# Scatter factors two groups ahead, gates in eights, U tiles in pairs, one store less, dense blocks ended together

## What was changed

- The factors of groups 0 and 1 are built at the end of `phase(66)`; after that, a turn builds groups two further on than those that TensorE multiplies in it. `right` is built by VectorE where q % 4 == 1, else by ScalarE.
- The gates come from DRAM in loads of 8 tiles' worth (1 MB) into two tiles of their own; the U tiles come in pairs of 1 MB.
- The second half's `x1` is not written to DRAM.
- The dense blocks' moments are taken together, ScalarE normalises from PSUM, and VectorE multiplies and adds ln2's factors.

The diff; left out are the declarations of the new small tiles and semaphores, the index arithmetic of `tile_gates`, which follows from `GATES`, and ScalarE's call of `dense_std` and `dense_normal`:

```diff
@@ -109,7 +109,17 @@
 SPREADS = {67: range(0, 6), 68: range(6, 12), 69: range(12, 18), 70: range(18, 24), 71: range(24, 29),
            72: range(29, 32)}
 STAGE = 32
+GATES = 8
 NSTAGE = DT // STAGE
+
+
+def right_by(q):
+
+
+    vector = q % 4 == 1
+    return vector, (q + 3) // 4 if vector else q - (q + 2) // 4 + 1
+
+
 DENSE_AT = 73
 AHEAD = 3
 
@@ -264,12 +274,13 @@
         right = [nc.alloc_sbuf_tensor_at("right0", [P, SPREAD, P], F32, offset=gates_at),
                  over_w("right1", [P, SPREAD, P], 4 * D)]
         by_pick = over_w("by_pick", [P, DB, 3, P], 5 * D)
-        du = [over_w(f"du{i}", [P, KT, P], D * i) for i in range(4)]
+        du_pair = [over_w(f"du{i}", [P, 2, KT, P], 2 * D * i) for i in range(2)]
+        du = [t[:, i, :, :] for t in du_pair for i in range(2)]
         dg = [over_w(f"dg{i}", [P, DT], 4 * D + DT * i) for i in range(4)]
-        stage = [over_late(f"stage{i}", [P, NKEY // 4, STAGE, 4], NKEY * STAGE * i) for i in range(2)]
+        stage = [over_late(f"stage{i}", [P, NKEY // GATES, STAGE, GATES], NKEY * STAGE * i) for i in range(2)]
         dv = [over_late(f"dv{i}", [P, D], D * i) for i in range(4)]
         da = [t[:, i * DT:(i + 1) * DT] for t in (gg, rr) for i in range(2)]
-        dgt = [t[:, :].rearrange("p (t a) -> p t a", a=4) for t in (x1_next, x1_now)]
+        dgt = [over_late(f"dgt{i}", [P, DT, GATES], 4 * D + DT * GATES * i) for i in range(2)]
         dx = [over_w(f"dx{i}", [P, D], D * i) for i in range(DB)]
         ident = sb("ident", [P, P])
         ident_a = sb("ident_a", [P, P])
...
@@ -463,10 +477,10 @@
                     if h == 0:
                         eng.wait_ge(w_split, A3_SPLIT + 4 + j + 1)
                     eng.dma_start(w_slot[j], w_q[tile_of(h, j)]).then_inc(w_in[j], 16)
-                eng.wait_ge(x1_ready, BPH * (h + 1))
-                eng.dma_start(x1_d[h * HALF:(h + 1) * HALF, :].rearrange("(b p) d -> p b d", p=P),
-                              x1).then_inc(x1_stored, 16)
                 if h < NHALF - 1:
+                    eng.wait_ge(x1_ready, BPH * (h + 1))
+                    eng.dma_start(x1_d[h * HALF:(h + 1) * HALF, :].rearrange("(b p) d -> p b d", p=P),
+                                  x1).then_inc(x1_stored, 16)
                     load_ln(ln_gb, 0, ln_in)
                 with eng.Fori(1, QT // 4) as i4:
                     for j in range(4):
...
@@ -484,22 +498,23 @@
                               ).then_inc(g_written[k % 2], 16)
                 if k == 0:
                     eng.wait_ge(sc_mm, 2 * QT)
-                    for i in range(4):
-                        tile_u(i)
+                    for m in range(2):
+                        tiles_u(m)
             for k in range(2):
                 eng.wait_ge(g_written[k], 16 * NSTAGE // 2)
             for i in range(NKEY):
-                if i % 4 == 0:
-                    eng.wait_ge(*((da_ready, i - 4) if i >= 8 else (spread_mm, NSPREAD)))
-                    eng.dma_start(dgt[i // 4 % 2].rearrange("p (k t) a -> p k (t a)", k=NSTAGE),
-                                  g_d[:, :, i * STAGE:(i + 4) * STAGE].rearrange("k p n -> p k n")
-                                  ).then_inc(dgt_in[i // 4 % 2], 16)
+                if i % GATES == 0:
+                    if i >= 2 * GATES:
+                        eng.wait_ge(da_ready, i - GATES)
+                    eng.dma_start(dgt[i // GATES % 2][:, :, :].rearrange("p (k t) a -> p k (t a)", k=NSTAGE),
+                                  g_d[:, :, i * STAGE:(i + GATES) * STAGE].rearrange("k p n -> p k n")
+                                  ).then_inc(dgt_in[i // GATES % 2], 16)
                 if i >= 4:
                     eng.wait_ge(dv_mm, i - 3)
                 eng.dma_start(dv[i % 4][:, :], peer_v[i * P:(i + 1) * P, :]).then_inc(dv_in[i % 4], 16)
-                if i + 4 < NKEY:
+                if i % 2 and i + 4 < NKEY:
                     eng.wait_ge(du_mm, i + 1)
-                    tile_u(i + 4)
+                    tiles_u((i + 3) // 2)
             for k in range(DB):
                 eng.wait_ge(dfin, k + 1)
                 eng.dma_start(out[(NGB + k) * P:(NGB + k + 1) * P, :], dx[k][:, :]).then_inc(dstored, 16)
...
@@ -760,7 +781,7 @@
                                    bias=by_pick[:, blk, 1, t + k:t + k + 1])
                 eng.drain()
                 eng.activation(right[q % 2][:, :, :], right[q % 2][:, :, :], ACT.Relu, scale=-1.0, bias=ones[:, :]
-                               ).then_inc(right_ready[q % 2], 1)
+                               ).then_inc(right_by_scalar, 1)
 
             def spread_out(q):
 
@@ -770,7 +791,7 @@
                 eng.wait_ge(spread_mm, q + 1)
                 bank = 2 + 2 * (q % 3)
                 eng.activation(stage[k % 2][:, :, t:t + SPREAD, :].rearrange("p g t a -> p t g a"),
-                               ps[:, bank:bank + 2, :].rearrange("p b (t g a) -> p (b t) g a", g=NKEY // 4, a=4),
+                               ps[:, bank:bank + 2, :].rearrange("p b (t g a) -> p (b t) g a", g=NKEY // GATES, a=GATES),
                                ACT.Copy).then_inc(spread_ev, 1)
 
             def tile_gelu(i):
@@ -831,13 +852,13 @@
                         eng.activation(by_pick[:, blk, :, :], ps[:, 2 + blk, 0:3 * P].rearrange(
                             "p (j t) -> p j t", j=3), ACT.Copy).then_inc(pick_ev, 1)
                     eng.drain()
+                    for q in range(2):
+                        if not right_by(q)[0]:
+                            spread_right(q)
                 for q in SPREADS.get(H, ()):
-                    if q % 2 == 0:
-                        spread_right(q)
-                    if q:
-                        spread_out(q - 1)
-                    if q == NSPREAD - 1:
-                        spread_out(q)
+                    spread_out(q)
+                    if q + 2 < NSPREAD and not right_by(q + 2)[0]:
+                        spread_right(q + 2)
 
             for H in range(NH):
                 b, p = divmod(H, 2 * HEADS)
...
@@ -1101,14 +1123,15 @@
                 if q >= 3:
                     eng.wait_ge(spread_ev, q - 2)
                 eng.wait_ge(left_ready, q + 1)
-                eng.wait_ge(right_ready[q % 2], q // 2 + 1)
+                by_vector_too, made = right_by(q)
+                eng.wait_ge(right_by_vector if by_vector_too else right_by_scalar, made)
                 for k in range(SPREAD):
                     mm = eng.matmul(ps[:, 2 + 2 * (q % 3) + k // 4, (k % 4) * P:(k % 4 + 1) * P],
                                     right[q % 2][:, k, :], left[q % 2][:, k, :], start=True, stop=True)
                 mm.then_inc(spread_mm, 1)
 
             def dense_u(i):
-                eng.wait_ge(du_in[i % 4], 16 * (i // 4 + 1))
+                eng.wait_ge(du_in[i // 2 % 2], 16 * (i // 4 + 1))
                 if i == 2:
                     eng.wait_ge(out_ev, 1 + 5)
                 if i >= 4:
@@ -1126,7 +1149,10 @@
                         mm = eng.matmul(ps[:, 2 + 2 * blk + j, :], da[i % 4][:, blk * P:(blk + 1) * P],
                                         dv[i % 4][:, j * HALF:(j + 1) * HALF],
                                         start=False, stop=False, skip_group_check=True)
-                mm.then_inc(dv_mm, 1)
+                    if i == NKEY - 1:
+                        mm.then_inc(dv_last, 1)
+                if i < NKEY - 1:
+                    mm.then_inc(dv_mm, 1)
 
 
             a1_split()
@@ -1532,10 +1558,10 @@
                     eng.wait_ge(spread_mm, q - 1)
                 blk, t = divmod(q * SPREAD, P)
                 cube = [P, SPREAD, P]
-                if q % 2:
-                    eng.tensor_tensor(right[1][:, :, :], by_pick[:, blk, 1, t:t + SPREAD].unsqueeze(2).to_broadcast(cube),
+                if right_by(q)[0]:
+                    eng.tensor_tensor(right[q % 2][:, :, :], by_pick[:, blk, 1, t:t + SPREAD].unsqueeze(2).to_broadcast(cube),
                                       count[:, :].unsqueeze(1).to_broadcast(cube), ALU.is_equal
-                                      ).then_inc(right_ready[1], 1)
+                                      ).then_inc(right_by_vector, 1)
                 eng.tensor_tensor(left[q % 2][:, :, :], by_pick[:, blk, 0, t:t + SPREAD].unsqueeze(2).to_broadcast(cube),
                                   count[:, :].unsqueeze(1).to_broadcast(cube), ALU.is_equal)
                 eng.drain()
...
@@ -1623,17 +1649,33 @@
                 inverse_of(fin_std, b + 1)
                 normalise(rows[:, :], mv2[:, 0:1], rstd2[:, 0:1], ln2_gb).then_inc(fin, 1)
 
-            def finish_dense(k):
-
-                banks = [ps[:, 2 + 2 * k + j, :] for j in range(2)]
-                moments(banks, dfin_var)
-                inverse_of(dfin_std, k + 1)
-                for j in range(2):
-                    eng.scalar_tensor_tensor(out=dx[k][:, j * HALF:(j + 1) * HALF], in0=banks[j], scalar=mv2[:, 0:1],
```

(73 more changed lines are left out.)

## The program it belongs to

```python
q = (xt @ wq).reshape(t, PEER_HEADS, 2, D_HALF)
scores = jnp.einsum('thpd,hpnd->thpn', q, sub_keys)
s1, i1 = lax.top_k(scores[:, :, 0], TOPK)
s2, i2 = lax.top_k(scores[:, :, 1], TOPK)
cand_s = (s1[..., :, None] + s2[..., None, :]).reshape(t, PEER_HEADS, TOPK * TOPK)
...
top_s, pos = lax.top_k(cand_s, TOPK)
idx = jnp.take_along_axis(cand_i, pos, axis=-1)
gate = jax.nn.softmax(top_s, axis=-1)
...
h = jnp.einsum('thkd,td->thk', u_tab[ib], xb)
act = jax.nn.gelu(h) * gb
out = jnp.einsum('thk,thkd->td', act, v_tab[ib])
x = layer_norm(ALPHA * x + out, ln2_g, ln2_b)
```

## Baseline

| what | before |
|---|---|
| time, median of 3 runs (lowest to highest) | 3170.4 us (3164.44 to 3173.65) |
| profiled execution: its time, its span | 3167.0 us, 3165.3 us |
| mean granted TensorE clock | 0.952 |
| busy: PE, DVE, ACT, POOL | 2858.5, 2356.4, 787.8, 1832.2 us |
| 2000 to 2100 us: PE, DVE, ACT busy, clock | 74.36, 82.16, 44.94 us, 0.83 |
| 2100 to 2200 us: PE, DVE, ACT busy, clock | 75.04, 82.53, 52.14 us, 0.86 |
| 2200 to 2300 us: PE, DVE, ACT busy, clock | 86.38, 67.37, 34.05 us, 0.90 |
| 2300 to 2400 us: PE, DVE, ACT busy, clock | 100.00, 72.87, 8.71 us, 1.00 |
| `du` loads: count, size each, median to landing | 128, 512.0 KB, 11.9 us |
| `dv` loads: count, size each, median to landing | 128, 512.0 KB, 12.8 us |

### Profiler output for the unedited kernel

The page is one execution under the profiler, slowest core; times in us unless marked ns, Lnnn a source line. Parts: engine busy times, 40 slices in busy tenths (PEclk is TensorE's granted clock), DMA queues, the critical chain, the costliest instruction groups (busy, mean ns, idle before and its releaser), DMA issues.

```text
span 3165.3 us, 31866 instructions
## 1 busy us (share of the span) xinstructions
PE 2858.5 (90%) x8826; PEld 1627.8 (51%) x8826; DVE 2356.4 (74%) x4860; ACT 787.8 (25%) x1477; POOL 1832.2 (58%) x1595
## 2 busy tenths in 40 slices
PE   8999799897999889969599986777999999999997
PEld 7887544443443334424244432254566666666664
DVE  5655688867688787878878989878667666677766
ACT  4765121121332323321221211355300000010000
POOL 0000357777778777777777777765455454455442
PEclk9999899998999999989699998888999999999999
DMA  5223499999999999999999999998999999999996
GB/s 190 96 98 108 187 329 372 403 381 360 397 372 373 388 360 406 405 372 374 371 385 360 361 330 338 335 348 306 349 397 404 391 394 397 401 387 383 390 399 246
DMA packets 320096, 1079.42 MB, mean 341 GB/s; under 512 B 32320, under 2 KB 65088, under 8 KB 318912
## 3 DMA queue, kind: packets, MB, share of 16 engines
q0 software_dynamic: 221184, 805.40, 67.1%
q1 hardware_dynamic: 97456, 267.46, 22.3%
q10 hardware_dynamic: 1296, 4.72, 0.4%
HBM read 1052.29 MB, written 25.17 MB: 340 GB/s over the span
## 4 chain that ended last, share of the span: by engine, by line
PE 62%; DVE 22%; DMA 6%; issue 4%; DVEq 3%; POOL 2%; ACT 2%; ACTq 0%; SPq 0%; POOLq 0%
PE ps L1083 14%; PE ps L1117 14%; PE ps L1126 14%; DVE u_area L1557 8%; PE ps L879 7%; PE ps L888 7%; DMA v_rows<-peer_v_dram,id_now 3%; DVE acc L1582 2%; PE ps L982 2%; PE ps L903 1%; PE ps L1106 1%; DMA u_area<-peer_u_dram,id_now 1%; POOL v_rows L541 1%; DVEq L1565 1%; PE ps L948 1%
## 5 line engine op out<-in xcount | busy, mean ns | idle before, releaser
L541 POOL DMA_INDIRECT v_rows<-peer_v_dram,id_now x768 | 948.3, 1235 | 600.0 <-DVE acc L1582 284.5
L1083 PE MATMUL ps<-v_rows,diag 128*128 128x512 f32 x1912 | 909.6, 632 | 242.3 <-ACT diag L726 157.7
L531 POOL DMA_INDIRECT u_area<-peer_u_dram,id_now x768 | 853.6, 1112 | 283.6 <-issue 209.1
L1083 PEld LDWEIGHTS ps<-v_rows,diag 128*128 128x128 f32 x1912 | 379.5, 203 | 726.8 <-issue 548.2
L1557 DVE CUSTOM_DVE_ANT_0 u_area<-u_area,x_now 128x1024 f32<-128x1024 f32 x512 | 603.5, 1223 | 89.5 <-DMA u_area<-peer_u_dram,id_now 82.3
L1117 PE MATMUL ps<-v_area,du 128*128 128x256 f32 x2048 | 462.6, 379 | 0.0
L1117 PEld LDWEIGHTS ps<-v_area,du 128*128 128x128 f32 x2048 | 389.1, 190 | 106.7 <-issue 60.3
L1582 DVE SCALAR_TENSOR_TENSOR acc<-v_rows,wact,acc 128x1024 f32<-128x1024 f32 x286 | 367.2, 1284 | 30.7 <-DMA v_rows<-peer_v_dram,id_now 3.2
L1557 DVE CUSTOM_DVE_ANT_0 u_area<-u_area,x_area 128x1024 f32<-128x1024 f32 x256 | 306.3, 1220 | 6.8 <-DMA u_area<-peer_u_dram,id_now 1.7
L716 ACT ACTIVATE hact<-hdot 128x8 f32<-128x8 f32 x96 | 20.0, 209 | 1140.4 <-DVE hdot L1557 1140.4
L879 PE MATMUL ps<-x_area,w_area 128*128 128x512 f32 x640 | 279.9, 592 | 0.0
(11 more groups left out here) (220 smaller groups left out, 2962.5 us busy)
## 6 DMA issues: line engine op xcount, KB each, us to landing
du<-u_t_dram SPq DMA_DIRECT2D x128, 512.0 KB, 11.9
dv<-peer_v_dram SPq DMA_DIRECT2D x128, 512.0 KB, 12.8
w_area<-w_mix_dram SPq DMA_DIRECT2D x64, 512.0 KB, 6.5
w_area<-w_q_dram SPq DMA_DIRECT2D x32, 576.0 KB, 6.9
gate_scratch<-stage SPq DMA_DIRECT2D x8, 2048.0 KB, 10.1
u_area<-peer_u_dram,id_now POOLq DMA_INDIRECT x768, 8.0
v_rows<-peer_v_dram,id_now POOLq DMA_INDIRECT x768, 7.9
w_area<-w_gb_dram SPq DMA_DIRECT2D x16, 640.0 KB, 5.3
```

The lines of the kernel that those rows point to most:

```text
L531: eng.indirect_dma_start(u_ring[s], None, peer_u, bass.IndirectOffsetOnAxis(ap=id_now[:, H // 2 % 2, k:k + 1], axis=0)).then_inc(u_in[s], 16)
L541: eng.indirect_dma_start(v_ring[s], None, peer_v, bass.IndirectOffsetOnAxis(ap=id_now[:, H // 2 % 2, k:k + 1], axis=0)).then_inc(v_in[s], 16)
L1083: mm = eng.matmul(ps[:, j, :], diag[:, s, :], v_ring[s][:, j * HALF:(j + 1) * HALF], start=False, stop=False, skip_group_check=True)
```

## Forecast, written ahead of the run

TensorE was taken to set the end, its dense tiles waiting for the scatter. Entry 22, pace 20 and last half-head 3, less 1, gave 44 us more: 3214 us, range 3188 to 3245.

## Measured

The edit cost 1.2% of the run time.

| | before | after |
|---|---|---|
| time, median | 3172.03 us (3164.44 to 3176.48, 4 runs) | 3208.73 us (3203.47 to 3211.9, 4 runs) |
| ratio to before, 95% interval | | 1.0117 (1.0103 to 1.013) |
| span of the profiled execution | 3165.3 us | 3201.7 us |
| mean granted TensorE clock | 0.952 | 0.945 |
| busy: PE, DVE, ACT, POOL | 2858.5, 2356.4, 787.8, 1832.2 us | 2853.2, 2347.0, 818.3, 1816.8 us |

A forecast was written before the change was run, and what follows sets the result against it.

The forecast's parts named there:

- The two waits: In the scatter, VectorE waits for the picks at the entry (22 us) and for same-turn multiplies in five half-heads (20 us).
- the end moves with the first dense tile: Dense tiles, the last 860 us: TensorE works without a gap, so the end shifts as much as the first tile.
- The entry costs 22 us: Scatter entry: VectorE stands until the picks come, builds two groups, then selects and dots; the combine starts some 22 us later.
- Each turn loses 4 us, 20 in all: Scatter pace: each group waits for a multiply in its own phase; five half-heads lose about 4 us each, 20 together.
- A turn takes 29 us from the combine's start: VectorE's part of a scatter turn: combine, multiplies and last build add to 29 us, against 25.3 us before.
- The last half-head costs 3 us: End of the scatter: the last half-head loses about 3 us.
- The other parts are worth 1 us: Outside the scatter order: dropped store, dense blocks' end and gates in eights give little back; 1 us is subtracted.
- U pairs are only a risk: U loads: pairs get 17 us to land, where single tiles took 11.9; this adds risk only.
- The rival: Scatter: two ready groups remove VectorE's 6 us stalls from six half-heads, entry hidden; about 3135 us, chance of faster 0.08.

## Looking back

### Why the prediction was right

The main cause of the slower kernel is the order in which VectorE now builds the scatter factors. It made VectorE wait, in program order, for TensorE, twice over. This cost 21.4 us at the scatter's entry and 17.9 us over the five turns after it; the two spans differ by 36.4 us, as the changed kernel's trace was 5.5 us ahead when it came to the scatter. With the order and the split (who builds `right`) put back the kernel took 3170.13 us, 1.001 times the kernel before; with only the split put back it stayed at 3209.67 us.

The forecast was 3214 us, and 3208.73 was measured. The two waits had been forecast, and both were found. The total came close (44 us forecast, 36.7 measured) in part because errors in single terms went both ways, as the list shows.

- *TensorE's program is unchanged and its dense tiles run without a gap, so the end moves with the first dense tile.* It held. From the first `dense_v` to TensorE's end it took 869.4 us before and 870.9 us after.
- *The entry costs 22 us*, because the first two groups are built ahead of a selection and eight dots, while the picks that they need arrive only behind TensorE's combine. Measured 21.4 us: VectorE waited 15.92 us for the picks, and TensorE then 22.70 us for VectorE. With these two builds moved to the start of the next turn, that stretch went from 38.9 back to 17.2 us, and the kernel took 3193.46 us instead of 3208.73; but the builds lengthened that next turn by nearly 8 us, so the net worth of the placement is about 14 us in the scatter.
- *Each turn loses 4 us, 20 in all*, because every factor now waits for a multiply of the same turn, the last one included. Measured 17.9 us, 2.5 to 3.4 us in each of turns 67 to 70 and 5.9 us in turn 71. So the wait for the multiplies was there but cost about 3 us a turn, and the sum came near 20 only through turn 71. There a cause that the forecast had put at nothing came on top: ScalarE's longer work, about 2.8 us by the trace of the kernel in which VectorE built `right` of all odd groups again. The mechanism was shown by giving the factors a third buffer, so that each waits for one multiply less: the five turns fell from 205.5 to 185.3 us and the kernel took 3192.06 us.
- *A turn takes 29 us from the combine's start, with a first multiply of 3.74 us and a combine of 2.94 us behind it.* In turn 68 it took 27.5 us. Right behind the turn's slow combine the first multiply took 1.78 us (2.54 us in turn 67) and the next combine 1.72 us, together 3.2 us less. Two things were left out on the other side. Where ScalarE makes one `right` after another, its next copy comes 4.46 us after the last, not 3.5, and in turn 68 TensorE's last multiply ended 0.8 us later than at an even pace (in the whole scatter TensorE waited for `right` 8 times, 5.1 us in all). And the last group of turn 68 has its `right` from VectorE, so building it took 3.7 us and not 2.6. With VectorE building `right` of all odd groups again, the five turns took 202.2 us instead of 205.5, but the kernel's time did not fall (3209.67 against 3208.73 us).
- *The last half-head costs 3 us.* This term was too large: it measured 0.5 us (13.7 against 13.2).
- *The other parts are worth 1 us.* With them alone the kernel took 3170.13 us against 3167.43, 0 to 6 us slower; with them and the new split, in the old order, 3168.95 us, between 3 us faster and 4 us slower. A gain of 1 us was not seen, and it is too small for these intervals. At the end, VectorE finished 14.1 us after TensorE's last matmul where it had been 14.2: ScalarE took over the normalising, but VectorE has two passes a block as before, and its first one waits for ScalarE.
- *U pairs are only a risk.* The risk did not come true: the pairs landed in 8.7 us, and in the changed kernel TensorE never waited for one.
- The rival, that two groups in stock take VectorE's waits out and give about 3135 us, fails first on the number of buffers. With two, a factor can be built ahead only after the multiply that frees its buffer, and this multiply now belongs to the same turn. Stock was bought by waiting, and VectorE's waits for the multiplies rose from 31.1 to 63.7 us in the scatter. A third buffer did not make the rival true either: with it and the first two groups built in turn 67 the kernel took 3172.77 us, 1.0019 times the kernel before, and VectorE still waited 34.9 us. Whether a larger stock would gain was not tried.

The length of VectorE's builds is what the Trainium skill, "VectorE: DVE Perf Modes", section on the TRN2 errata, gives for an fp32 `tensor_tensor`: (N + 151)/0.96 ns, from which an estimate at N = 1024 is 1224 ns. The trace agrees, with 1.22 and 1.23 us for each.

The long gap at the entry also came with a lower clock. The granted clock was 0.60 on average in the 23 us in which TensorE had 0.66 us of work, and the combine behind them took 3.78 us where later ones take 1.72: the two levels of the clock are 1.2 and 2.4 GHz. The Trainium skill, "TensorE: Matmul & The Clock Gate", section "What's actually happening", says that the throttled state is the default and activity releases it, and the trace agrees, with that 0.60. This is a small part of the loss, because turns began with a slow combine before the change as well: at the entry it took 3.47 us before and 3.78 us after, in turn 68 it took 3.78 us before and 3.70 us after.

### What to carry to other kernels

Building ahead helps only where there is a buffer that is free before the consumer's work of this turn: with two buffers, "two ahead" turns the producer into the consumer's follower, and whatever comes next in the producer's program order is delayed too. Before moving work earlier in an in-order engine, ask when its input arrives and what it will stand in front of; here 6 us of builds held up 16 us of work that had hidden behind TensorE's combine. And before handing an engine's work to another, check that this work, and not a wait, sets its pace: here moving `right` from VectorE to ScalarE, in either order, changed nothing that could be measured in the kernel's time, and in one turn of the new order ScalarE became what TensorE waited for.

### What the hardware showed that had not been expected

U tiles twice as large landed sooner: pairs of 1024 KB in 8.7 us, where single tiles of 512 KB took 11.9, and the unchanged `dv` loads in 8.4 us instead of 12.8. It is not the slower scatter that did it: the kernel with the old building order and the old split showed the same 8.7 and 8.4 us. In the two kernels with a third buffer the pairs took 10.4 and 10.3 us, and the reason for this was not sought. The gates' loads, twice as large, took 20.2 us instead of 17.3 and 18.6. Over the dense tiles the DMA engines moved 391 GB/s in both kernels, at a share of 1.02 before and 1.00 after, so the landing was shorter at the same throughput, and TensorE had no use for it. Fewer packets were needed (293,713 instead of 320,096), but which of the larger rows, the larger loads or the fewer issues shortened the landing was not separated. The Trainium skill, "DMA: Bandwidth & Descriptors", section "Bandwidth", advises loads of 1 MiB or more, for the bandwidth. The trace bears it out only in part: the U pairs of 1 MiB landed sooner, the gates' loads of 1 MiB did not, the GB/s stayed the same, and the kernel's time shows no gain.
